# Window keys in a tile of their own, and some loads from ScalarE's queue, in a hybrid decoder layer

**Profiler page.** One profiled execution on the slowest core, in us unless ns is written; L12 is line 12 of the kernel. 1 busy time (PEld: TensorE's weight loads), 2 busy tenths in 40 slices (PEclk: granted clock), 3 DMA queues, 4 the chain that ended last, 5 costly groups with the idle time before them and its releaser, 6 DMA issues.

```text
span 1164.6 us, 22358 instructions
## 1 busy us (share of the span) xinstructions
PE 1100.9 (95%) x8538; PEld 1000.3 (86%) x8538; DVE 667.5 (57%) x1174; ACT 487.7 (42%) x773; POOL 185.6 (16%) x313
## 2 busy tenths in 40 slices
PE   6999999989599997999998989999999989999997
PEld 5888788778588785799988978899999989999997
DVE  4467993776476623566555576455533345666663
ACT  3200230357467523344334476463432234645541
POOL 1020023745123463000010030010000000001100
PEclk9999999999899998999999999999999999999999
DMA  6791253655538757476547435742542222232201
GB/s 203 172 247 54 83 186 116 175 137 129 135 86 262 230 145 226 144 214 198 189 112 258 130 107 169 262 137 84 171 138 80 79 99 78 73 109 73 73 1 77
DMA packets 172035, 164.24 MB, mean 141 GB/s; under 512 B 42341, under 2 KB 152962, under 8 KB 171802
## 3 DMA queue, kind: packets, MB, share of 16 engines
q1 hardware_dynamic: 161946, 134.77, 38.3%
q0 software_dynamic: 9984, 28.05, 8.2%
HBM read 154.21 MB, written 12.73 MB: 143 GB/s over the span
## 4 chain that ended last, share of the span: by engine, by line
PE 75%; SPq 7%; DVE 6%; issue 5%; ACT 4%; DMA 2%; POOL 0%; DVEq 0%; ACTq 0%
PE banks L1672 23%; PE banks L1926 15%; PE banks L1053 13%; PE banks L1319 3%; SPq L670 2%; PE banks L1623 2%; PE banks L1626 2%; SPq L690 2%; PE banks L1587 1%; PE banks L1059 1%; DVE rounded L3045 1%; PE banks L1386 1%; SPq L711 1%; SPq L721 1%; PE banks L1374 1%
## 5 line engine op out<-in xcount | busy, mean ns | idle before, releaser
L1672 PE MATMUL banks<-rounded 128*128 128x288 f32 (+1 forms) x2304 | 297.1, 289 | 3.1 <-DVE rounded L3172 2.6
L1672 PEld LDWEIGHTS banks<-rounded 128*128 128x128 f32 x2304 | 291.5, 188 | 6.7 <-DVE rounded L3172 3.3
L1926 PE MATMUL banks<-rounded 128*128 128x272 f32 x1536 | 195.1, 289 | 3.8 <-DVE rounded L3354 3.8
L1926 PEld LDWEIGHTS banks<-rounded 128*128 128x128 f32 x1536 | 194.5, 190 | 4.5 <-issue 3.1
L1053 PE MATMUL banks<-arena 128*128 128x256 f32 (+1 forms) x800 | 187.6, 394 | 0.0
L3045 DVE TENSOR_TENSOR rounded<-arena,rounded 128x2048 fp32r<-128x2048 f32 x63 | 146.1, 2319 | 71.0 <-ACT rounded L2156 70.9
L1053 PEld LDWEIGHTS banks<-arena 128*128 128x128 f32 x800 | 150.4, 190 | 31.8 <-issue 2.1
L2156 ACT ACTIVATE rounded<-arena 128x2048 fp32r<-128x2048 f32 x63 | 120.2, 1907 | 23.4 <-PE banks L1587 8.6
L3354 DVE TENSOR_TENSOR rounded<-arena,rounded 128x1088 fp32r<-128x1088 f32 x64 | 82.9, 1304 | 60.2 <-ACT rounded L2433 60.2
L2433 ACT ACTIVATE rounded<-arena 128x1088 fp32r<-128x1088 f32 x64 | 71.1, 1113 | 81.1 <-PE banks L1926 80.0
L2274 ACT ACTIVATE arena<-banks 128x256 f32<-128x256 f32 (+1 forms) x64 | 25.4, 397 | 126.5 <-PE banks L1672 126.5
(11 more groups left out here) (460 smaller groups left out, 1548.6 us busy)
## 6 DMA issues: line engine op xcount, KB each, us to landing
arena<-in_w_up SPq DMA_DIRECT2D x22, 1024.0 KB, 5.5
arena<-in_w_down SPq DMA_DIRECT2D x16, 1024.0 KB, 5.1
arena<-in_w_in SPq DMA_DIRECT2D x13, 1024.0 KB, 10.0
arena<-in_w_out SPq DMA_DIRECT2D x8, 1024.0 KB, 6.1
arena<-in_cache_mem_kv SPq DMA_DIRECT2D x16, 512.0 KB, 7.2
upper<-in_cache_nsa_kv SPq DMA_DIRECT2D x118, 64.0 KB, 2.2
upper<-in_cache_nsa_kv POOLq DMA_DIRECT2D x106, 64.0 KB, 2.4
arena<-in_cache_nsa_kv SPq DMA_DIRECT2D x90, 64.0 KB, 2.2
```

Source lines behind the costliest of these rows:

```text
L1672: ins = mm(bank(b, N), w[:, k], a[:, k, toks], start=(k == 0 and z == 0), stop=(k == K - 1 and z == 2))
L1926: ins = mm(bank(4 * (m % 2) + 2 * j + h, HALF), w[:, k, j * P:(j + 1) * P], h_split[:, t % 3, p, i, h * HALF:(h + 1) * HALF], start=(t % 1 ...
```

**Starting point.**

| what | value |
|---|---|
| profiled execution's own time | 1166.26 us |
| its span | 1164.6 us |
| TensorE busy (matmul / weight load) | 1100.9 us (95%) / 1000.3 us (86%) |
| VectorE / ScalarE / GpSimd busy | 667.5 us (57%) / 487.7 us (42%) / 185.6 us (16%) |
| TensorE busy, 262 to 295 / 295 to 307 us | 32.48 of 33 us / 0.36 of 12 us |
| TensorE busy, 307 to 396 / 440 to 462 us | 86.35 of 89 us / 13.99 of 22 us |
| TensorE busy, 462 to 500 us | 38.00 of 38 us, granted clock 0.93 of full |
| chain that ended last | PE 75%, SyncE's queue 7%, DVE 6% |

**Reference program.**

```python
a = rmsnorm(x, p['g_mix_pre'])
proj = a @ p['w_in']
...
def nsa_compress(rows, pe, w1, w2):          # keys with w_cmpk1/2, values with w_cmpv1/2
    blocks = rows.reshape(bsz, nb, BLK, NSA_KV, HEAD_DIM) + pe
    flat = blocks.transpose(0, 1, 3, 2, 4).reshape(bsz, nb, NSA_KV, BLK * HEAD_DIM)
    return gelu(flat @ w1) @ w2
...
past = cache_kv[page_table].reshape(bsz, past_len, 4, NSA_KV, HEAD_DIM)   # k_cmp, v_cmp, k_sel, v_sel
o = g[..., 0:1] * o_c + g[..., 1:2] * o_s + g[..., 2:3] * o_w   # compressed, selected, window branch
```

**Change tried.** Window keys get tiles of their own (`win_k`). SyncE's order in the sample attention becomes: window of the first group, selected keys, window keys of the second group, selected values, window values. The values' compression weight `w_cmpv1` goes out from ScalarE inside the pair loop (i = 12 and 16), and `w2` earlier on SyncE. Of the second halves of the relays every other one moves to VectorE, with a counter of its own. The second rows of x and the small vectors are loaded from ScalarE's queue.

```diff
+        win_k = [place(512, at).rearrange("p (n d) -> p n d", n=WT)
+                 for at in (att0 + 4992, att0 + 5504, att0 + 1536, R + 25600)]
         def keys_page(b, kc):
-            return kv_pg[:, KV_AT[kc % 4], b, :, 0:P]
+            return win_k[b] if kc == 4 else kv_pg[:, KV_AT[kc], b, :, 0:P]
...
-                RELAY_AT.setdefault((1, 8 * _u + _k), []).append(4 * _u + _k)
+                RELAY_AT.setdefault((1 + _k % 2, 8 * _u + _k // 2), []).append(4 * _u + _k)
...
+        def second_half_relaid(eng, j):
+            if j < 4:
+                eng.wait_ge(sem("relaid_1"), j + 1)
+            else:
+                eng.wait_ge(sem("relaid_1"), 5 + (j - 4) // 2)
+                if j > 4:
+                    eng.wait_ge(sem("relaid_2"), (j - 3) // 2)
...
         def sel_keys(eng, kc, known):
...
-            eng.wait_ge(sem("s_mm"), 20 if kc == 0 else KC_ORDER.index(kc) * 4 + 4)
+            eng.wait_ge(sem("s_mm"), KC_ORDER.index(kc) * 4 + 4)
...
         # SyncE, start
             x_load(0)
             sp.dma_start(ident, A["consts"][:, 0:P]).then_inc(sem("ident_in"), 16)
-            (the six loads of vecs)
-            x_load(1)
             weights(1)
...
         # SyncE, row loads
                 if n == 3:
                     sp.wait_ge(sem("y_mm"), 8)
                     compress_weights(0, 0)
+                    for v, name in enumerate(("w_cmpk2", "w_cmpv2")):
+                        for h in range(2):
+                            sp.dma_start(w2[h * 64:h * 64 + 64, v, :], A[name][0]).then_inc(sem("w2_in"), 16)
...
-                if n == 7:
-                    (the same four loads of w2)
...
-                if j in (9, 12):
-                    sp.wait_ge(sem("cmp_done"), 3 + (j == 12))
-                    compress_weights(1, int(j == 12))
...
         # SyncE, sample attention (before: per group, window keys and values last)
+            sp.wait_ge(*step("prompt_attn_done"))
+            window_keys(0)
+            window_values(0)
+            for kc in (0, 1):
+                sel_keys(sp, kc, known)
+            window_keys(1)
+            for kc in (0, 1):
+                sel_values(sp, kc, known)
             weights(1)
-            sp.wait_ge(sem("snew_mm"), NG2)
+            window_values(1)
+
+            weights(1)
+            sp.wait_ge(sem("s_mm"), NG2 * 20)
...
         # ScalarE, start
+            act.dma_start(x_a[:, 1, :], A["x_prompt"][0, P:2 * P, :]).then_inc(sem("rows_in_1"), 16)
+            (the six loads of vecs)
...
         # ScalarE, pair loop
+                if i in (12, 16):
+                    part = int(i == 16)
+                    act.wait_ge(sem("cmp_done"), 3 + part)
+                    src = A["w_cmpv1"][0].rearrange("(s d) m -> s d m", d=HD)[:, part * 32:part * 32 + 32]
+                    for h in range(2):
+                        act.dma_start(w1[part][h * 64:h * 64 + 64, :, h * 64:h * 64 + 64], src).then_inc(sem(f"w1_in_{part}"), 16)
...
         # VectorE, pair loop
+                for j in RELAY_AT.get((2, i), ()):
+                    relay(dve, cp, j, 1, "relaid_2")
```

More of the change, by code:

```diff
@@ L671, in known_pages @@
                     for q in seqs for p in range(first, last)}
+        def second_half_relaid(eng, j):
[5 more added lines that the diff above has]
+                    eng.wait_ge(sem("relaid_2"), (j - 3) // 2)
         def raw_relaid(eng, j):
-            for half in range(2):
-                eng.wait_ge(sem(f"relaid_{half}"), j + 1)
+            eng.wait_ge(sem("relaid_0"), j + 1)
+            second_half_relaid(eng, j)
         def raw_pages(eng, j, known, first, last, arrived):
@@ L692, in raw_pages, with relay @@
                     .then_inc(sem(arrived), 16)
-        def relay(eng, copy, j, half):
+        def relay(eng, copy, j, half, name):
             u, k, slot = j // 4, j % 4, raw_slot(j)
@@ L701, in relay @@
             src = raw_rows(j).rearrange("p n (g d) -> p (n g) d", g=2)[:, :, half * 32:half * 32 + 32]
-            signal(copy(relaid[half][:, :, k * 32:k * 32 + 32], src.rearrange("p n d -> p d n")), f"relaid_{half}")
+            signal(copy(relaid[half][:, :, k * 32:k * 32 + 32], src.rearrange("p n d -> p d n")), name)
         def sel_keys(eng, kc, known):
@@ L830, in _, with window_keys, window_values @@
                     compress_weights(0, 1)
-                if n == 7:
-                    for v, name in enumerate(("w_cmpk2", "w_cmpv2")):
-                        for h in range(2):
-                            sp.dma_start(w2[h * 64:h * 64 + 64, v, :], A[name][0]).then_inc(sem("w2_in"), 16)
                 if j in (8, 9, 10):
                     known.update(known_pages(sp, (j - 3,), 0, SP_PAGES))
-                if j in (9, 12):
-                    sp.wait_ge(sem("cmp_done"), 3 + (j == 12))
-                    compress_weights(1, int(j == 12))
             win = A["cache_win_kv"][0]
[L843 to L856, removed]
+            def window_keys(gg):
                 for b in range(4):
                     w = win[gg * 4 + b].rearrange("(n p) z g d -> z p n (g d)", p=P)
-                    sp.wait_ge(sem("s_mm"), gg * 20 + b + 1)
-                    sp.dma_start(keys_page(b, 4), w[0]).then_inc(sem(f"k_win_{b}"), 16)
+                    if gg:
+                        sp.wait_ge(sem("s_mm"), 16 + b + 1)
+                    sp.dma_start(win_k[b], w[0]).then_inc(sem(f"k_win_{b}"), 16)
+            def window_values(gg):
+                if gg:
+                    sp.wait_ge(sem("sample_pv"), 4 * gg)
                 for b in range(4):
@@ L863, in _ @@
                     sp.dma_start(v_win[:, b], w[1]).then_inc(sem("v_win_in"), 16)
+            sel_pages(sp, 0, 0, known)
+            raw_relaid(sp, 4 * CU - 1)
+            weights(3)
+            sel_pages(sp, 0, 1, known)
+            sp.wait_ge(*step("prompt_attn_done"))
[6 more added lines that the diff above has]
+                sel_values(sp, kc, known)
             weights(1)
-            sp.wait_ge(sem("snew_mm"), NG2)
+            window_values(1)
+            weights(1)
+            sp.wait_ge(sem("s_mm"), NG2 * 20)
             for t in range(2):
@@ L1312, in cmp1 @@
                         pe.wait_ge(*step(("w1a_zeroed", "w1b_zeroed")[part]))
-                        pe.wait_ge(sem(f"relaid_{part}"), 4 * u + 4)
+                        if part == 0:
+                            pe.wait_ge(sem("relaid_0"), 4 * u + 4)
+                        else:
+                            second_half_relaid(pe, 4 * u + 3)
                         if first:
@@ L1956, in _ @@
             fn = act.activation
+            act.dma_start(x_a[:, 1, :], A["x_prompt"][0, P:2 * P, :]).then_inc(sem("rows_in_1"), 16)
+            for i, n in enumerate(("g_mix_pre", "g_x_pre", "g_mlp_pre", "g_mem")):
+                act.dma_start(vecs[i * 8:i * 8 + 8, :], A[n][0].rearrange("(k p) -> k p", p=P))\
+                    .then_inc(sem("vecs_in"), 16)
+            act.dma_start(vecs[32:36, :], A["b_glu"][0].rearrange("(k p) -> k p", p=P)).then_inc(sem("vecs_in"), 16)
+            act.dma_start(vecs[36:44, :], A["g_mlp_post"][0].rearrange("(k p) -> k p", p=P)).then_inc(sem("vecs_in"), 16)
             act.wait_ge(*step("eps_set"))
@@ L2085, in _ @@
                     for j in RELAY_AT.get((1, i), ()):
-                        relay(act, lambda o, a: fn(o, a, ACT.Copy), j, 1)
+                        relay(act, lambda o, a: fn(o, a, ACT.Copy), j, 1, "relaid_1")
                 if i < NPAIR:
@@ L2787, in _ @@
                 for half in range(2):
-                    relay(dve, cp, j, half)
+                    relay(dve, cp, j, half, f"relaid_{half}")
             for part, name in enumerate(("w1a_zeroed", "w1b_zeroed")):
@@ L2910, in _ @@
                 for j in RELAY_AT.get((0, i), ()):
-                    relay(dve, cp, j, 0)
+                    relay(dve, cp, j, 0, "relaid_0")
+                for j in RELAY_AT.get((2, i), ()):
+                    relay(dve, cp, j, 1, "relaid_2")
                 if i == 9:
```

**After the run.** Faster: a run takes 1.5% less time than it did.

The changed kernel takes 1148.43 us (median of 4 runs, 1144.77 to 1153.94) against 1167.89 us before (4 runs): 19.5 us less, ratio 0.9845 with a 95% interval from 0.9807 to 0.9883. The profiled execution took 1144.77 us, the fastest of the four.

The account below looks back on a forecast made before the run. TensorE was taken to bound the kernel nearly everywhere; idle places give 8.0 + 2.5 + 2.1 + 1.5 = 14.1 us, of which 13.5 taken: 1155.0 us, between 1151.0 and 1160.5.

Parts of the forecast that it names:

- The window keys: Second half of the sample attention: all 8.0 us of TensorE's wait come back, plus 2 to 3 us of slow clock.
- The compression weight: Wait before the third compression product: 11.64 us shrinks by about 2.1 us, the weight commands' time on SyncE, no more.
- The second-layer weight: Compression: loading these weights earlier helps little, because the gap before the third compression product swallows it.
- The start: Kernel start: second rows leave about 3 us earlier from the other queue; 1.5 us gain counted.
- Small stalls by relays and commands: ScalarE's commands and relays moved to VectorE in the pair loop: small stalls, so 13.5 of 14.1 us taken.
- The rival: ScalarE's commands hold exponentials several us each; the 8 us become a wait for values: near 1174 us; slower 0.03.

**Why the prediction had the direction right and the size wrong.**

The change gained 19.5 us (1167.89 to 1148.43 us). The main cause is that two waits of TensorE on SyncE's row of load commands went: in the sample attention 10.7 us (with the window keys' own tile and SyncE's new order alone, the stretch of the sample attention takes 103.10 instead of 113.77 us, and 103.10 or 103.11 us in every run that had them), and in the compression 6.8 to 10.7 us (its stretch takes 212.55 and 212.83 us with the whole change, against 219.58 and 223.25 us in two profiles of the old code there, those of the kernel with the window part alone and of the kernel before; with both weights put back on SyncE it takes 219.34 us again). Together that is 17.4 to 21.4 us, with the measured 19.5 us inside.

- **The window keys: right.** The prediction counted 8.0 us of waiting and 2 to 3 us of slow matmuls after it, 10.5 us in all; 10.7 us came. The 2.7 us beside the wait fit the clock: 0.93 of full over the 38 us behind the wait before, and 1.00 from 436 to 474 us after. The keys now leave at 418.96 us, ahead of the values, and TensorE takes them at 436.75 us without a wait.

- **The compression weight: the mechanism was right, the size was the step that failed.** The prediction saw that the page loads, not the weight, end the 11.64 us wait before the third compression product, but counted of the weight only its own 2.08 us on SyncE: the gap was to shrink by that "and no more". It missed two terms. The page command behind the weight is held up: with the weight put back on SyncE alone it took 2.85 us instead of 0.33 us, so that the row lost 4.7 us and not 2.1 us. This could be read before: in the trace of the kernel before the page command behind the weight took 3.22 us. And the clock: after the waits of 5.28 to 11.64 us the first 16 matmuls of the product took 3.85 to 3.99 us, after those of 0.65 to 3.51 us they took 2.12 us. The prediction used just this in the sample attention and left it out here. With the weight back, 5.6 to 5.9 us of the stretch return (5.2 us where the second-layer weight was back as well). On the kernel before, the weight's move alone gained 2.3 or 6.0 us, by which of the two profiles of the old code it is held against. The Trainium skill's page "TensorE: Matmul & The Clock Gate", Part 1, gives two levels of the clock, 1.2 and 2.4 GHz, the lower after idleness; the trace agrees, with a granted clock of 0.50, that is 1.2 GHz, over the 5 us behind the wait when the weight was put back, and of 1.00 over the 5 us from the product's start with the whole change.

- **The second-layer weight (`w2`): wrong way round.** The prediction said that the gap swallows its earlier loading. Its four commands stood in the same row of SyncE that ends the gap, 2.4 us of it, so taking them out shortened the gap: put back alone, they cost 1.3 to 2.9 us of waiting and 1.3 to 1.6 us of the stretch. The prediction, which put them at about nothing, failed to ask what else lay in the row it had named.

- **The start: 1.5 us expected, none seen.** The second rows did land earlier, but the small vectors now stand behind them in ScalarE's queue: TensorE's first instruction waits 7.6 to 7.9 us for them instead of 5.5 to 5.6 us. The last of them still goes out at 3.44 us (3.53 us before); it lands later, and no run tests why. The later wait for the second tile (2.4 us in all before, 1.3 us after) gives that back, and what is left is less than the differences between executions.

- **Small stalls by relays and commands: right in kind.** 0.6 us was taken off; the waits on VectorE's scaling grew from 2.1 to 3.1 us (3.0 or 3.1 us in all five profiles with relays moved to VectorE, 2.1 us in the three without) and those on ScalarE's copies from 1.6 to 2.0 us. The rival, several us of stall per weight command and a new wait for the values, did not come: ScalarE issued the weight at 280.8 us, the wait for the product still ended with the pages, and from 395 to 500 us TensorE has no wait left.

Open stays how much of the compression's gain a typical execution before had to give: its wait was 11.64 us in one profile and 8.1 us in another with the same code there. How much of it needs the relays on VectorE is open too: they gained nothing with both weights put back on SyncE (219.34 against 219.58 us), but the stretch took 217.30 us with the values' weight moved alone and 214.12 us with the relays and the start moved as well, a difference of 3.2 us of which 1.87 us are the slow matmuls.

**What to carry to other kernels.**

Where a queue of load commands is one serial row up to the landing that the bottleneck waits for, every command ahead in that row counts, not only the one that is moved: add up the row between its last free moment and that landing. A load can cost the row more than its own command, since the command behind it may be held up: look at the duration of the next one (here 2.80 to 3.22 us instead of 0.33 us, in all four profiles with this weight on SyncE; whether its size or its many small pieces do it, no run shows). And where a wait gets shorter, look at the clock behind it: here the slow matmuls went with the wait.

The Trainium skill's page "DMA: Bandwidth & Descriptors", section "Issuing engines are not separate DMA queues", says that starting loads from several engines saves only the sequencer's time, usually small relative to the load. SyncE's time is just what was saved here, and it was not small: 4.7 us of its row for a weight that took 7.1 us to land from ScalarE's queue (median).

**What the runs showed that was not expected.**

- One page command behind the two commands of the compression weight took 2.85 us, where 0.33 us is the median.
- The same part of SyncE's row (27 page commands with the weight among them) took 32.2 us in the kernel before, from 271.63 to 303.82 us, and 29.6 us in the run with the window part alone, from 270.83 to 300.38 us, with the same code.
- TensorE ran its next 16 matmuls at full pace after 0.65, 2.24 and 3.51 us of idleness (2.12 us each time) and at about half after 5.28, 5.92, 7.28, 8.1 and 11.64 us (3.85 to 3.99 us).
- Shortening the compression alone lengthened the later wait for the window keys from 8.0 to 10.0 us.
